# Transposing three of four normed blocks of x by DMA, and issuing the FFN's first x1 loads earlier, in a fused decoder layer

## The edit

Blocks 9 to 36 whose number isn't a multiple of 4 are no longer transposed on TensorE and copied by VectorE: a transposing DMA issued by SP writes xb straight to xT, once xb is scaled and the old xT is read. TensorE's projections and values, and ScalarE's next square into the same xb, wait on that DMA's semaphore. In the FFN, SP issues the loads of blocks 4 and 5 of x1 ahead of g_post_ffn and of the waits for the last two stores, and not in the loop. Some memsets signal another semaphore; what waits for them is the same work. The diff, cut to what acts:

```diff
     return TRB if a < 9 else turn_bank(POS[a - 8], "a")
 
 
+def turned(a):
+
+    return a >= 9 and a % 4 != 0
+
+
+def pe_turns(a):
+
+    return a + 1 if a < 9 else 9 + (a - 8) // 4
+
+
+def dma_turns(a):
+
+    n = a - 8 - (a // 4 - 2)
+    return (n + 1) // 2, n // 2
+
+
+def dma_turn_no(a):
+
+    return a - 9 - (a // 4 - 2)
+
+
 def super_of(B):
     return (B - 1) // 4 + 1
 
...
 
     def a_tr(a):
         pe.wait_ge(s.a_xb, a + 1)
-        wait_bank(claim(a_bank(a), s.a_xT, a + 1))
+        wait_bank(claim(a_bank(a), s.a_xT, pe_turns(a)))
         for c in range(8):
             ins = pe.transpose(out=bank_bf(t, a_bank(a))[:, c, :], in_=t.xb[a % 2][:, c * 128:(c + 1) * 128], identity=t.ident_b[:])
         ins.then_inc(s.a_tr, 1)
...
     def project(sn, name, bk=None):
         c0 = {"k": 512}.get(name) if name == "k" else 128 * int(name[1]) + (768 if name[0] == "u" else 0)
         n = chunk_no(sn, name)
-        pe.wait_ge(s.a_xT, 4 * sn + 1)
+        pe.wait_ge(s.a_xT, pe_turns(4 * sn))
+        if sn > 2:
+            for i in range(2):
+                pe.wait_ge(s.d_aT[i], 16 * dma_turns(4 * sn)[i])
         bk, before = ring_bank(st, (sn, name), s.g_ev, n + 1) if bk is None else take_bank(st, (sn, name), bk, s.g_ev, n + 1)
         wait_bank(before)
         for c in range(8):
...
 
     def values(B, bk):
         sn, bi = super_of(B), (B - 1) % 4
-        pe.wait_ge(s.a_xT, B + 1)
+        if turned(B):
+            pe.wait_ge(s.d_aT[dma_turn_no(B) % 2], 16 * (dma_turn_no(B) // 2 + 1))
+        else:
+            pe.wait_ge(s.a_xT, pe_turns(B))
         wait_bank(take_bank(st, ("v", B), bk, *((s.kv_rows, 2) if B == 32 else (s.v_sb, B)))[1])
         c0, c1 = (512, 768) if B == 32 else (640, 768)
         for c in range(8):
...
         act.wait_ge(loaded, count)
         if 2 <= a < 9:
             act.wait_ge(s.a_ms, a - 1)
+        elif a >= 9 and turned(a - 2):
+            act.wait_ge(s.d_aT[dma_turn_no(a - 2) % 2], 16 * (dma_turn_no(a - 2) // 2 + 1))
         elif a >= 9:
-            act.wait_ge(s.a_tr, a - 1)
+            act.wait_ge(s.a_tr, pe_turns(a - 2))
 
         out = t.mix_in[a % 2][:] if a < 9 else t.xb[a % 2][:]
         act.activation(out=out, in_=x_rows(t, a)[:], func=AF.Square, accum_out=t.ssq[a % 2][:, 0:1]).then_inc(s.a_sq, 1)
...
             sample(p, 12)
             if values_of_slot(p) is not None:
                 values(values_of_slot(p), turn_bank(p, "v"))
-            if norm_of_slot(p) is not None:
+            if norm_of_slot(p) is not None and not turned(norm_of_slot(p)):
                 a_tr(norm_of_slot(p))
             part(2)
             qk(p + 2, 0)
         elif p < NSLOT - 1:
             if p == LATE:
-                pe.wait_ge(s.a_xT, 37)
+                pe.wait_ge(s.a_xT, pe_turns(36))
+                for i in range(2):
+                    pe.wait_ge(s.d_aT[i], 16 * dma_turns(36)[i])
             pt(p, 0)
             pt(p, 1)
             up_of(0)
...
                 v_evac(values_of_slot(p))
             if values_of_slot(p) == 32:
                 kv_rows()
-            if norm_of_slot(p) is not None:
+            if norm_of_slot(p) is not None and not turned(norm_of_slot(p)):
                 a_evac(norm_of_slot(p))
             if p > 0:
                 g_mean(p - 1)
...
         sp.wait_ge(s.win_a, min(8, (1024 * c + 1023) // 1280 + 1))
         sp.dma_start(out=t.wo_stage[c], in_=d.w_o[c * 128:(c + 1) * 128, :]).then_inc(s.d_wo[c], 16)
 
+    def turn(a):
+
+        sn, bi = super_of(a), (a - 1) % 4
+        sp.wait_ge(s.a_xb, a + 1)
+        sp.wait_ge(s.v_mm, 4 * (sn - 2))
+        sp.dma_start(out=t.xT[sn % 2][:, :, bi * 128:(bi + 1) * 128], in_=t.xb[a % 2], transpose=True).then_inc(s.d_aT[dma_turn_no(a) % 2], 16)
+
     def store(p):
 
         B = ORD[p]
...
     sp.dma_start(out=d.v_sample[:, 127, :], in_=t.z0[0:NS, 128:256]).then_inc(s.d_new, 16)
     sp.dma_start(out=d.pool_sample[:, 14, :], in_=t.z0[0:NS, 256:768]).then_inc(s.d_new, 16)
     load_x(12)
+    turn(9)
     sp.wait_ge(s.wo_ready, 8)
     sp.dma_start(out=t.sel[0:120].rearrange("p t g b -> p (t g b)"), in_=d.c_sel).then_inc(s.d_spl, 16)
     for r in range(2):
...
     sp.dma_start(out=t.sbias[:], in_=d.c_sbias).then_inc(s.d_sbias, 16)
     for h in range(8):
         sp.dma_start(out=t.sink_hb[h * 16:(h + 1) * 16, :], in_=d.sinks[:, h:h + 1].partition_broadcast(16)).then_inc(s.d_sbias, 16)
+    turn(10)
     sp.wait_ge(s.u_halo, 1)
     sp.wait_ge(s.u0, 2)
     sp.wait_ge(s.q0z, 2)
...
             sp.wait_ge(s.s_out, 2)
             for h in range(8):
                 sp.dma_start(out=t.attn0[0:NS, h * 64:(h + 1) * 64], in_=t.o_hb[h * 16:(h + 1) * 16, :]).then_inc(s.d_attns, 16)
+        if q + 1 < NSLOT and norm_of_slot(q + 1) is not None and turned(norm_of_slot(q + 1)):
+            turn(norm_of_slot(q + 1))
         store(q - 1)
         a = q + 13
         if a < 33:
...
 
     sp.wait_ge(s.z, 2 * NSLOT)
     sp.wait_ge(s.out_p, 48)
+    load_norm(4)
+    load_norm(5)
     sp.dma_start(out=t.g_post_ffn_bc[:], in_=d.g_post_ffn.partition_broadcast(128)).then_inc(s.d_gffn, 16)
     sp.wait_ge(s.d_z[0], z_dmas(NSLOT - 1))
     sp.wait_ge(s.d_z[1], z_dmas(NSLOT - 2))
...
             sp.dma_start(out=d.conv_sample[:, 0, :], in_=d.sconv.rearrange("(b i) c -> b i c", i=2)[:, 1, :]).then_inc(s.out, 16)
             st.out += 1
         for i in range(4):
-            if w < LAST:
+            if w < LAST and 4 * w + i > 1:
                 load_norm(4 * w + 4 + i)
             if w == LAST - 1 and i == 3:
                 load_norm(MINI)
```

More of the change, by code:

```diff
@@ L168, in build_program @@
         s.a_tr = sem("a_tr")
+        s.d_aT = [sem("d_aT0"), sem("d_aT1")]
         s.g_ev = sem("g_ev")
@@ L238, in build_program @@
         s.s_exp = sem("s_exp")
-        s.u0_zero = sem("u0_zero")
         s.q0_zero = sem("q0_zero")
@@ L250, in build_program @@
         s.d_gpm = sem("d_gpm")
-        s.dd0_zero = sem("dd0_zero")
         s.sum0 = sem("sum0")
@@ L483, in uses_of @@
     return (["pt0", "pt1"] + ["x0"] * (parts[0] is not None) + ["pv"] + ["x1"] * (parts[1] is not None)
-            + ["s"] * (2 <= p <= 11) + ["v"] * (values_of_slot(p) is not None) + ["a"] * (norm_of_slot(p) is not None)
+            + ["s"] * (2 <= p <= 11) + ["v"] * (values_of_slot(p) is not None) + ["a"] * (norm_of_slot(p) is not None and not turned(norm_of_slot(p)))
             + ["x2"] * (parts[2] is not None))
@@ L692, in qk @@
         if p == 0:
-            pe.wait_ge(s.q0_zero, 3)
+            pe.wait_ge(s.q0_zero, 4)
         if B == 0:
@@ L1146, in mix_act @@
                 act.wait_ge(s.a_xb, 37)
-                act.wait_ge(s.a_tr, 37)
+                act.wait_ge(s.a_tr, pe_turns(36))
+                for i in range(2):
+                    act.wait_ge(s.d_aT[i], 16 * dma_turns(36)[i])
                 act.wait_ge(s.v_mm, 32)
@@ L1228, in a_evac @@
     def a_evac(a):
-        dve.wait_ge(s.a_tr, a + 1)
+        dve.wait_ge(s.a_tr, pe_turns(a))
         if a == 0:
@@ L1330, in sample @@
         if k == 0:
-            dve.wait_ge(s.dd0_zero, 1)
+            dve.wait_ge(s.p_zero, 3)
             for g in range(4):
@@ L1722, in store_rows @@
         st.out_p += 3
-    pool.memset(t.U0[:], 0.0).then_inc(s.u0_zero, 1)
+    pool.memset(t.U0[:], 0.0).then_inc(s.q0_zero, 1)
     pool.memset(t.q0z[:], 0.0).then_inc(s.q0_zero, 1)
@@ L1733, in mix_pool @@
     pool.memset(t.P[1][:], 0.0).then_inc(s.p_zero, 1)
-    pool.memset(t.dd0[:], 0.0).then_inc(s.dd0_zero, 1)
+    pool.memset(t.dd0[:], 0.0).then_inc(s.p_zero, 1)
     pool.wait_ge(s.d_win[1], 16)
@@ L1746, in block0_qk @@
                                 op=ALU.add))
-        pool.wait_ge(s.q0_zero, 2)
+        pool.wait_ge(s.q0_zero, 3)
         pool.wait_ge(s.qsc, 8)
@@ L1758, in block0_u @@
     def block0_u():
-        pool.wait_ge(s.u0_zero, 1)
+        pool.wait_ge(s.q0_zero, 1)
         pool.tensor_tensor(out=t.U0[:, :, 16:32], in0=t.raw[:, 5:9, 16:32], in1=t.fm[:, 6:10].unsqueeze(2).to_broadcast([128, 4, 16]),
```

## The program it belongs to

```
h = rms_norm(x, g_pre_mix);  z = h @ w_in + b_in          # q, k, v | u (4 pooling groups)
attn = sliding_window_attention(q, k, v, sinks)           # window 128, 8 heads, 2 kv heads
pool = (trailing_mean(u, 2/4/8/16) - u) @ w_pool * pool_scale
mix = concat(rms_norm(attn, g_attn_out), rms_norm(pool, g_pool_out)) @ w_o
x = x + rms_norm(mix, g_post_mix)
up = rms_norm(x, g_pre_ffn) @ w_up                        # 1024 -> 2 * 2816
c = causal depthwise conv (width 3) of up
ffn = (gelu(c[..., :D_FF]) * c[..., D_FF:]) @ w_down
y = x + rms_norm(ffn, g_post_ffn)
```

## The kernel as it stood

| | |
|---|---|
| median of 3 runs | 1395.87 us (1394.21 to 1398.2) |
| profiled execution | 1395.74 us, span 1394.7 us; cores 1390.8 to 1394.7 us |
| TensorE busy | 1339.4 us (96%) |
| VectorE busy | 953.6 us (68%) |
| ScalarE busy | 795.2 us (57%) |
| GpSimd busy | 539.9 us (39%) |
| mean granted clock, all cores | 0.990 to 0.994 |
| chain that ended last, TensorE's part | 81% |

### One profiled run, no edit

How to read it: one execution, slowest core, us unless ns; L and a number is a source line. 1 busy time by engine, 2 the same in 40 slices (tenths; PEclk the granted TensorE clock), 3 DMA queues, 4 the chain that set the end, 5 groups by cost and what they waited for, 6 DMA issues and landing times.

```text
span 1394.7 us, 27899 instructions; the slowest of 8 cores (1390.8 to 1394.7 us)
## 1 busy us (share of the span) xinstructions
PE 1339.4 (96%) x8554; PEld 684.9 (49%) x8554; DVE 953.6 (68%) x2032; ACT 795.2 (57%) x1716; POOL 539.9 (39%) x636
## 2 busy tenths in 40 slices
PE   4899999999999979999999999999999999999998
PEld 2455665555554434444544544544454454454454
DVE  3588778888887763675487388467548738847872
ACT  4589788899877542564365166246435516625631
POOL 2555454676564622333143143233224314322321
PEclk9999999999999989999999999999999999999999
DMA  9845546778677699202211310310221031023004
GB/s 295 244 110 138 137 107 157 180 167 188 147 137 147 126 189 181 50 11 61 46 16 31 76 16 14 78 28 4 62 46 16 31 76 15 17 51 50 1 18 76
DMA packets 51461, 123.39 MB, mean 88 GB/s; under 512 B 14089, under 2 KB 23527, under 8 KB 51252
## 3 DMA queue, kind: packets, MB, share of 16 engines
q0 software_dynamic: 20992, 50.77, 23.3%
q1 hardware_dynamic: 29756, 70.69, 16.3%
q10 hardware_dynamic: 568, 0.14, 0.0%
HBM read 104.52 MB, written 37.33 MB: 102 GB/s over the span
## 4 chain that ended last, share of the span: by engine, by line
PE 81%; DVE 6%; DMA 4%; issue 4%; ACT 2%; POOL 1%; SPq 0%; DVEq 0%; ACTq 0%; POOLq 0%
PE ps L551 40%; PE ps L2025 20%; PE ps L673 6%; PE ps L767 6%; DMA y_prompt<-z 2%; PE ps L714 2%; DVE ps L1268 1%; DMA W_up<-w_in 1%; PE ps L858 1%; PE ps L706 1%; ACT P L1002 1%; PE ps L2004 1%; DMA x_in<-y_prompt 1%; PE ps L682 1%; PE ps L756 1%
## 5 line engine op out<-in xcount | busy, mean ns | idle before, releaser
L2210 DVE SCALAR_TENSOR_TENSOR act_out<-ps,cwb,act_out 128x510 f32<-128x510 f32 x672 | 461.5, 743 | 162.3 <-ACT act_out L562 160.1
L562 ACT ACTIVATE act_out<-ps,cwb 128x510 f32<-128x510 f32 x352 | 273.1, 776 | 291.1 <-PE ps L551 282.9
L597 POOL TENSOR_TENSOR act_out<-act_out 128x510 bf16<-128x510 f32 x176 | 226.3, 1288 | 416.9 <-ACT act_out L569 415.8
L551 PE MATMUL ps<-xT,W_up 128*128 128x512 bf16 x1536 | 338.0, 381 | 1.3 <-DVE act_out L580 0.6
L2025 PE MATMUL ps<-W_dn,act_out 128*128 128x512 bf16 (+1 forms) x1408 | 309.0, 379 | 0.0
L551 PEld LDWEIGHTS ps<-xT,W_up 128*128 128x128 bf16 x1536 | 150.0, 98 | 181.6 <-issue 5.7
L2025 PEld LDWEIGHTS ps<-W_dn,act_out 128*128 128x128 bf16 (+1 forms) x1408 | 149.5, 107 | 146.2 <-issue 1.3
L551 PE MATMUL ps<-xT,up_pool 128*128 128x512 bf16 x640 | 142.3, 384 | 7.1 <-DVE act_out L2210 7.1
L551 PE MATMUL ps<-xT,W_in 128*128 128x512 bf16 x640 | 139.5, 379 | 0.0
L1002 ACT ACTIVATE P<-ps,nm 128x256 bf16<-128x256 f32 (+2 forms) x264 | 119.7, 468 | 22.4 <-DVE nm L1268 22.1
L767 PE MATMUL ps<-W_o,mixT 128*128 128x512 bf16 x528 | 124.8, 379 | 3.5 <-DVE z L1203 3.4
(11 more groups left out here) (228 smaller groups left out, 1523.2 us busy)
## 6 DMA issues: line engine op xcount, KB each, us to landing
z<-xp POOLq DMA_DIRECT2D x32, 512.0 KB, 5.7
y_prompt<-z SPq DMA_DIRECT2D x32, 512.0 KB, 3.8
act_out<-xp SPq DMA_DIRECT2D x31, 512.0 KB, 5.6
x_in<-y_prompt SPq DMA_DIRECT2D x28, 512.0 KB, 4.0
y_prompt<-z POOLq DMA_DIRECT2D x24, 512.0 KB, 5.5
W_up<-w_up POOLq DMA_DIRECT2D x16, 384.0 KB, 6.1
W_dn<-w_down POOLq DMA_DIRECT2D x2, 2816.0 KB, 39.3
W_up<-w_in SPq DMA_DIRECT2D x8, 640.0 KB, 14.9
```

The lines of the kernel that those rows point to most:

```text
L551: ins = pe.matmul(out=bank(t, bk), lhsT=up_weights(t, hv, j, c), rhs=t.x1nT[:, c, :], start=(c == 0), stop=(c == 7))
L562: act.activation(out=cc_of(t, k, hv)[:, 0:WOUT], in_=bank(t, up_bank(k, hv))[:, 2:512], func=AF.Identity, bias=t.cwb[:, ch, 3:4], scale=t. ...
L597: pool.tensor_tensor(out=t.a_sb[:, j, 0:WOUT], in0=cc_of(t, k, 0)[:, 0:WOUT], in1=cc_of(t, k, 1)[:, 0:WOUT], op=ALU.mult).then_inc(s.a_mul, 1)
L2210: dve.scalar_tensor_tensor(out=c, in0=bank(t, up_bank(k, hv))[:, i:i + WOUT], scalar=t.cwb[:, hv * NJ + j, i:i + 1], in1=c, op0=ALU.mult, ...
```

## Expected

The prediction took TensorE to bound the kernel where the change acts, with ScalarE close behind. From 1395.9 us it took 9.5 us for the transposes and 2 us for the FFN stall: about 1384.5 us, range 1376 to 1400.

## Measured

Change in run time: +1.7%.

The changed kernel takes 1419.34 us (median of 10 runs) against 1395.05 us of the kernel before on the same chip: ratio 1.0167, 95% interval 1.0156 to 1.0178. It is slower by 1.7%, some 23 us. The medians are over all ten runs, of which two of the changed kernel (four cores at a granted clock of 0.81 to 0.84) and one of the kernel before were some 200 us slower; the ratio is that of the other runs. The profiled execution took 1419.97 us, with spans of 1409.8 to 1418.9 us by core, so all cores are slower, and not by the same amount.

The account below looks back on a forecast made before the run.

Parts of the forecast that it names:

- TensorE bounds the mixer: In the mixer, 340 to 380 us: TensorE bounds, busy 39.1 of 40 us at full clock, ScalarE close behind at 35.5.
- 21 x 0.61 = 12.8 us leave TensorE's queue, 9 to 10 of them gained: In the mixer: 21 blocks' transposes at 0.61 us each leave TensorE, 12.8 us in all, counted as 9 to 10.
- The new DMA meets its deadline in the likeliest case: In the mixer: each transposing transfer likeliest lands within 8.7 us, before ScalarE squares into the same xb buffer.
- The stall at the FFN's start goes, and most of it comes back as a wait for W_dn: At the FFN's start: ScalarE's 8.4 us wait for x1 goes, most returns as waiting for W_dn; 2 us gained.
- The strongest way to a slower kernel: In the mixer: transfers land later than 8.7 us, 21 stalls of about 1.5 us, about 1415 us; slower had 0.17.

## Afterwards

### Why the prediction was wrong

It forecast 1384.5 us, in a range of 1376 to 1400 us, with 0.69 for faster; the kernel takes 1419.34 us. The main cause is a part of the trace that it didn't look at: the cache copies (k_sample, v_sample, pool_sample, conv_sample, from DRAM to DRAM) that stand in SP's queue behind the x1 loads. With the loads earlier, the copies start before the down projection's weights W_dn have landed and hold them up, and TensorE stands still for 24.1 to 29.6 us by core. With the x1 loads moved alone, and no transposing DMA, the kernel takes 1415.63 us, ratio 1.0127; with the copies made to wait for W_dn in the changed kernel it takes 1399.95 us, ratio 1.0022.

- **TensorE bounds the mixer.** Right as far as it went, at 39.1 of 40 us busy. But "busy" was nearly read as "nothing else binds", with 3 us of 12.8 taken off for ScalarE. With the 21 blocks' transposes left out and nothing put in their place, the kernel gained 4.9 us (ratio 0.9964).
- **21 x 0.61 = 12.8 us leave TensorE's queue, 9 to 10 of them gained.** This term was mis-sized even for free transposes. The recorded 0.61 us overlaps its neighbours, and the group held the stream for 0.45 us. In the one slot looked at, 0.20 us of that came back ahead of the product of P and v, which by the starts waits for VectorE's copy of PT, and the slot was 0.20 us shorter. Right in direction, and half in size.
- **The new DMA meets its deadline in the likeliest case.** The 8.7 us that the trace gave were right, and so was the median: with the DMAs alone they land in 5.8 to 6.7 us by core, and in the changed kernel in 5.9 to 7.6. But a deadline that 21 transfers have to meet on each of 8 cores isn't decided by a median. With the DMAs alone each core's slowest lands in 9.3 to 13.1 us, ScalarE waits one to four times on a core, up to 5.4 us, and the slowest of 8 cores is the time. With the DMAs alone the mixer's mean length is 341.1 us against 340.8 before, while the longest core's grew by 3.5 us, and the kernel took 1401.29 us, ratio 1.0026. A third buffer gave the DMAs a slot more: the waits were gone, though no DMA landed sooner, and the kernel took 1391.05 us, ratio 0.9975. The 3.8 and 5.7 us of plain stores and accumulating loads of twice the bytes were the wrong yardstick: a block takes 1056 packets of 248 B, and its 256 KB take longer than 512 KB of a plain store (4.6 us).
- **The stall at the FFN's start goes, and most of it comes back as a wait for W_dn.** Right in mechanism: the down projection starts 7.8 to 8.7 us sooner after W_dn's first issue, and TensorE then waits for W_dn's second half. The step that failed is the assumption that W_dn lands as before, at 46.6 us after its issue. It lands at 66.8. The x1 loads pull the next two loads forward in SP's queue, and with them the copies behind, which now start while W_dn's last rows are under way. Those of k_sample and v_sample go as single packets of 127 x 512 B = 65,024 B for each of 16 DMA engines. While they pass, W_dn's queue gets 55 packets of 2 KB through in 10 us, where alone it had got 418 through in 5 us. With the same copies in 512 B rows, half of them issued some 12 us later, the mean wait for W_dn fell from 27.1 to 11.3 us; with the copies after W_dn, to 5.7 us. The term was put at 2 us of gain and is 18.3 us of loss: 26.1 us of wait less 7.8 us of earlier start. With the copies held back it comes to nothing that can be seen, as the kernel then takes 1399.95 us (ratio 1.0022) against 1401.29 us (1.0026) with the loads put back. A small misreading changes nothing in this: the second half of W_dn was needed at 534.6 us, where the prediction has 534.8, so the slack was 2.2 us.
- **The strongest way to a slower kernel.** The prediction named 1415 us, by landings over 8.7 us that stall ScalarE in most slots. The mechanism exists, but in a few slots and not in most, and with the DMAs alone the loss is 0.26%, some 4 of the 23 us. That its time lies near the measured one is chance.

The Trainium skill, page "DMA: Bandwidth & Descriptors", section "Queues, rings and completion order", says that each DMA engine goes round its queues and switches only at the end of a packet. The trace agrees where the large packets pass: from 540 to 545 us 32 packets of the copies' queue, 16 of them large, passed beside 32 of W_dn's of 2 KB. Beside the copies in 512 B rows 1660 of what the profile counts as packets passed to 186 of W_dn's from 540 to 545 us, 9 to one, so there a turn isn't one row. That the wait was 15.8 us shorter with rows fits the rule, but how much of it is owed to the rows' later issue isn't shown.

The Trainium skill, page "Advanced Engine Details and Errata", section "X-Bar Transpose (TRN2)", says that "TRN2 transpose DMAs are as fast as regular DMAs". In time to landing under this kernel's traffic the measurement differs and decides: 6.9 us in the median on the slowest core for 256 KB, where plain stores of 512 KB take 4.6 us.

How much of the 12.8 us is lost to overlap and how much to waits for VectorE and ScalarE was read from one slot's timeline, and was not tried.

### What to carry to other kernels

When a load is moved forward in a queue, read on in that queue: what stands behind it comes forward too, and what counts is the last transfer that it can now run into. Big DRAM-to-DRAM copies belong behind the last transfer that an engine waits for: held back there, they left 5.7 us of wait in the mean, and cut into rows 11.3 us. A transfer with a deadline is judged by its slowest landing over all repeats and cores, and a third buffer may be worth more than a faster path. A busy share near 1 says that little is lost now, not that removed work turns into time: read from the starts what the work held, and what would come due next.

### What the runs showed of the hardware that was not expected

- A DRAM-to-DRAM copy with contiguous runs of 65,024 B takes the DMA engines almost for itself: in 5 us q1 moved 1.01 MB in 35 packets and the other queue 0.05 MB in 23, and in the next 5 us 1.04 MB in 32 and 0.07 MB in 32.
- Such a copy is issued by SP in 0.56 to 0.58 us. In rows of 512 B, half of it took SP up to 5.51 us to issue, and what stands behind it in SP's queue comes that much later.
- A transposing DMA of 128 x 1024 bf16 goes as 1056 packets of 248 B in the mean. It lands in 3.1 us at best, in 5.7 to 9.2 us in the median by core and kernel, and in up to 15.1 us under load.
- Such DMAs raise the DMA share in the mixer from 0.76 to 0.97 and more and cost a mixer that gives them time little: 336.9 us in the mean with three buffers against 335.5 us with no transposes at all.
- The cores, within 0.2 us of each other in the mixer's length before, spread over 6.6 us once a deadline is missed now and then. In the two other kernels with the same mixer code the lengths were 337.2 to 351.3 us (copies after W_dn) and 340.0 to 348.9 us (copies in rows), so one core's time is a matter of chance by some us.
